# Eight-core decoder layer: order of gate products, place of the sample projections, and splitting of the sample state transfers

## The chip, the cores and the metric

The kernel runs as one program on the 8 cores of one Trainium2 chip. The cores form two dies (cores 0 to 3 and 4 to 7). The metric is the device time of the slowest core in microseconds (us), for one execution. The engines of a core are TensorE (PE, whose weight loads are shown apart as PEld), VectorE (DVE), ScalarE (ACT), GpSimd (POOL) and SyncE (SP), which here only issues transfers and waits.

## The reference

One layer of a decoder with two parallel branches, run over eight prompts of 2048 tokens and over 128 single-token samples that carry their own states:

```
h    = rmsnorm(x, g_mix) * (1 + scale_m) + shift_m            # scale, shift, gate from silu(c) @ w_ada
q, k, v, g_ret, x_lru, g_lru = split(h @ w_in)                # six blocks of 512 columns
o, s_ret  = retention(rotary(q), rotary(k) / sqrt(128), v)    # 4 heads of 128, chunks of 128 tokens
ret_out   = silu(g_ret) * groupnorm(o)
xc        = causal_dwconv(x_lru, width 4)
r, i      = sigmoid(xc @ w_r + b_r), sigmoid(xc @ w_i + b_i)  # 8 diagonal blocks
hl        = linear_recurrence(exp(-8 r softplus(-lam)), sqrt(1 - a^2) * i * xc)
x        += gate_m * (concat(ret_out, hl * gelu(g_lru)) @ w_out)
h         = rmsnorm(x, g_ffn) * (1 + scale_f) + shift_f
x        += gate_f * ((gelu(causal_dwconv(h @ w_up_conv, width 3)) * (h @ w_up_gate)) @ w_down)
y         = rmsnorm(x, g_final)
```

The samples go through the same with one token each. For a sample, retention is a product of its query with its own 4 x 128 x 128 state, and the state is then scaled, gets the outer product of key and value added, and is written out.

## The kernel before

Each core computes one prompt and 16 of the samples. **Phase 1** (up to `w_out`) is cut into 16 slots, `tau` = 0 to 15. Each slot takes one tile of 128 tokens through the input projection, and later steps of earlier tiles run beside it: the gates and the group norm of tile tau-1, the output projection of tile tau-5. The sample work is spread over the slots as "background" (`pe_bg`, `act_bg`, `dve_bg`, `pool_bg`). **Phase 2** is the feed-forward part, over four supertiles of 512 tokens. Its weights are asked for on POOL's queue from slot 14 on.

Each engine has a hand-written program, one function for a slot (`pe_slot`, `act_slot`, `dve_slot`, `pool_slot`, `sp_slot`), and executes it strictly in that order. Semaphores tie the engines together. PSUM has eight banks, 0 to 7, and each bank passes from use to use in a fixed order: the filling engine waits until the last use was read (`pe_fill`, on the semaphore `free<bank>`), and the reader waits for `full<bank>`.

A slot of PE, in order:

1. the two gate products of tile tau-1, `wr` into bank 5 and `wi` into bank 6 (`pe_L2`, L681 and L683), each a single product of 512 columns; bank 5 must first have been emptied of the last use by DVE (`modT`), bank 6 by ACT (`catr`, L1133)
2. the query and the key projection, the two "halves" of the query/key products (`pe_qk_half`; eight products each, all of them L655), into banks 0 and 1
3. retention of tile tau-1 (`pe_o_kv`), the LRU projection `pe_L1` (L672), the transposes of a later tile of x (`pe_x`, L647, which wait for POOL's `h`, L1862)
4. the value and the gate projection (L655, banks 0 and 1), the output projection `pe_O` (L801), transposes of retention, background, scores; in slots 10 to 13 also the samples' retention `pe_s_out` (L865) and `pe_skv` (L874)

From slot 11 on the order differs: query half, `pe_skv`, key half and then the gate products (in slots 14 and 15 the gate products go ahead of the key half).

ACT reads the gate products with a tanh each (`u`, L1089, then `ig`, L1091), later changes table for the gelu (L1115), and does the norm of tile tau-1 (`gn`, L1123), for which it waits for POOL's `nb` (L1944). `act_square` (L1074) squares a tile of x for its norm; POOL and DVE then scale the tile, and SP loads the next tile of x.

The six column blocks of `w_in` (`win0` to `win5`) are loaded at the start on POOL's queue. The sample projections of blocks 0 to 3 ("sp", L839, eight products with 16 rows of output) run in slots 1 to 4, and that of the LRU blocks 4 and 5 ("lg", L831, 64 products of 16 columns) in slot 2. DVE applies the rotary to the samples' queries and keys in `dve_s_rope` (six operations of the kind of L1648) in slots 2 and 5. POOL runs the samples' convolution `pool_s_conv` (nine operations, L2004 to L2012) in the background of slot 4.

The samples' retention states are 4 MB a core, worked on in four groups of four samples (1 MB, tile `s_S`) in slots 10 to 14. For group g, SP loads the whole tile in one transfer (`sp_load_S`), PE reads it, DVE updates one head after another (L1604), and SP stores the whole tile in one transfer (`sp_store_S`), which waits for the last head; the next load waits for that store. On SP's queue the load of x and other transfers of the slot stand behind these.

Of the kernel before, what the change touches and what calls it, by code (L numbers as in the profile page):

```python
# [77 lines left out]
class Fills:  # L78
# [595 lines left out]


def pe_L2(e, B, S, F, i):
    c = i % 4
# [2 lines left out]
    pe_fill(e, S, F, "5", "L2", i)  # L680
    e.matmul(B["ps5"][:, :], B["wr"][:, c, :], B["xcb"][:], start=True, stop=True).then_inc(S["full5"], 1)  # L681
    pe_fill(e, S, F, "6", "L2", i)
    e.matmul(B["ps6"][:, :], B["wi"][:, c, :], B["xcb"][:], start=True, stop=True).then_inc(S["full6"], 1)  # L683


def pe_slot(e, B, S, F, tau):
    T = tau
    if tau >= 11:
# [6 lines left out]
        pe_qk_half(e, B, S, F, T, 1)  # L695
        if tau < 14:
            pe_L2(e, B, S, F, tau - 1)
    else:
        if tau >= 1:
            pe_L2(e, B, S, F, tau - 1)  # L700
        if T != 1:
            pe_qk(e, B, S, F, T)
    if tau >= 1:
        pe_o_kv(e, B, S, F, tau - 1)
    if T == 0:
# [3 lines left out]
        pe_L1_half(e, B, S, F, 0, 1)  # L709
        pe_qkT(e, B, S, F, 0)  # L710
        pe_L1(e, B, S, F, 1)
    else:
# [8 lines left out]
        pe_in(e, B, S, F, T, j, B["ps" + bank]).then_inc(S["full" + bank], 1)  # L721
    if tau >= 5:
        pe_O(e, B, S, F, tau - 5)
    if tau == 2:
        pe_bg(e, B, S, F, tau)
        pe_retT(e, B, S, F, 0, ret_bank(0))
    else:
        if tau >= 2:
# [90 lines left out]
    i.then_inc(S["full" + bank], 1)  # L819


def pe_bg(e, B, S, F, tau):

    if tau in ADA_SLOT:
        pe_ada(e, B, S, F, ADA_SLOT[tau])
    if tau == 2:
        e.wait_ge(S["s_h"], 1)
        pe_fill(e, S, F, "5", "lg")
        for n in range(8):
            for kc in range(8):  # L830
                i = e.matmul(B["ps5"][:, n * NS:(n + 1) * NS], B["win%d" % (4 + n // 4)][:, kc, cols(n % 4)], B["s_hT"][:, kc, :],  # L831
                             start=kc == 0, stop=kc == 7)
        i.then_inc(S["full5"], 1)
    if 1 <= tau <= 4:
        j = tau - 1
        e.wait_ge(S["s_h"], 1)
        pe_fill(e, S, F, "3", "sp", j)
        for kc in range(8):
            i = e.matmul(B["ps3"][0:NS, :], B["s_hT"][:, kc, :], B["win%d" % j][:, kc, :], start=kc == 0, stop=kc == 7)  # L839
        i.then_inc(S["full3"], 1)  # L840
# [296 lines left out]
def act_slot(e, B, S, F, tau, c):  # L1137
# [26 lines left out]
    if tau == 2:
        act_bg(e, B, S, F, tau, c)
        act_catr(e, B, S, F, 0, ret_bank(0))
    else:
        if tau >= 2:
            act_catr(e, B, S, F, tau - 2, ret_bank(tau - 2))
        act_bg(e, B, S, F, tau, c)  # L1170


def act_bg(e, B, S, F, tau, c):
    if tau == 2:
        e.wait_ge(S["full5"], F.up("5", "lg"))
        e.activation(B["s_xl"][:].rearrange("p a b -> p (a b)"), B["ps5"][:, 0:4 * NS], AF.Copy).then_inc(S["s_xl"], 1)
        e.activation(B["s_gl"][:].rearrange("p a b -> p (a b)"), B["ps5"][:, 4 * NS:8 * NS], AF.Gelu_apprx_tanh
                     ).then_inc(S["free5"], 1)
    if 1 <= tau <= 4:
        j = tau - 1  # L1180
        e.wait_ge(S["full3"], F.up("3", "sp", j))
        e.activation(B["s_proj"][:, cols(j, 512)], B["ps3"][0:NS, :], AF.Copy).then_inc(S["free3"], 1)
# [784 lines left out]


def pool_bg(e, G, B, S, F, tau, c):
    if tau == 4:  # L1970
# [8 lines left out]


# [16 lines left out]
    i.then_inc(S["s_vg"], 1)  # L1997


def pool_s_conv(e, B, S, c):  # L2000
# [5 lines left out]
    n = c(e.tensor_tensor(B["s_xc"][:], B["s_xc"][:], over(V(B, "clb"), NS), ALU.add))
    for k in range(3):
        c(e.tensor_tensor(B["s_a"][:], B["s_cl"][:, :, k, :], over(w[:, :, k], NS), ALU.mult))
        e.wait_ge(S["pool"], c.n)
        n = c(e.tensor_tensor(B["s_xc"][:], B["s_xc"][:], B["s_a"][:], ALU.add))  # L2010
# [229 lines left out]
```

## Time and profile before

| what | value |
|---|---|
| three runs | 917.98, 919.70 and 925.79 us; median 919.7 us |
| profiled execution | 923.16 us; span of its slowest core (core 2) 921.5 us |
| spans of the other cores | 915.1 to 921.2 us |
| mean granted TensorE clock of the cores | 0.980 to 0.986 |
| PE busy | 819.6 us (89%) |
| DVE, ACT, POOL busy | 557.6 us (61%), 420.8 us (46%), 284.0 us (31%) |
| DMA | 111.03 MB moved, mean 120 GB/s |

In the rows on stretches of time, the busy times of PE, PEld, DVE, ACT and POOL carry the count of instructions in brackets, and after the granted clock (PEclk, a share of full speed) stand the mean busy share of the 16 DMA engines and GB/s. All views are of core 2. The span runs from the first instruction to the last; 1.66 us of the profiled execution lie outside it. A product's time is its busy time; "idle before" in brackets is how long its engine stood still ahead of it and what released it.

### The profile page before, as it was taken

How to read it: one execution, taken by the hardware profiler on the slowest of the kernel's cores; microseconds unless marked ns; L12 is line 12 of the kernel's file. 1: busy time of each engine (PE TensorE's matmuls, PEld its weight loads, DVE VectorE, ACT ScalarE, POOL GpSimd, SP SyncE). 2: the span in 40 equal slices, each digit the busy share in tenths (PEclk: the TensorE clock that was granted, in tenths of full speed). 3: DMA queues.
4: the chain of work that ended last, by engine and by line, in shares of the span. 5: the costliest groups of instructions: out<-in, count | busy, mean ns of one | idle time of the engine just before them, and what ended most of it. 6: DMA issues, size and time to landing. Idle time of an engine off the chain costs nothing.

```text
span 921.5 us, 16131 instructions; the slowest of 8 cores (915.1 to 921.5 us)
## 1 busy us (share of the span) xinstructions
PE 819.6 (89%) x5188; PEld 410.7 (45%) x5188; DVE 557.6 (61%) x995; ACT 420.8 (46%) x711; POOL 284.0 (31%) x403
## 2 busy tenths in 40 slices
PE   0557899899989899889999599999999999999996
PEld 0533454455444444444555254444444444444442
DVE  0064788788988687884555224766337763366634
ACT  3023978687875566672233113443225433243410
POOL 4222446665575455641121141120410104200000
PEclk9999999999999999999999899999999999999998
DMA  8999995448645667799999835000350002530011
GB/s 214 171 165 174 184 177 116 92 111 164 190 138 131 174 185 177 185 177 162 204 241 192 143 72 136 23 23 2 80 142 33 24 1 73 127 99 1 1 39 77
DMA packets 52448, 111.03 MB, mean 120 GB/s; under 512 B 10336, under 2 KB 20240, under 8 KB 51088
## 3 DMA queue, kind: packets, MB, share of 16 engines
q0 software_dynamic: 19824, 53.22, 36.9%
q1 hardware_dynamic: 32544, 56.80, 19.2%
q8 instruction: 44, 0.72, 0.3%
q14 instruction: 36, 0.29, 0.1%
HBM read 126.70 MB, written 21.84 MB: 161 GB/s over the span
## 4 chain that ended last, share of the span: by engine, by line
PE 61%; DMA 17%; DVE 9%; issue 5%; POOL 3%; ACT 2%; another core or an unknown queue 1%; DVEq 0%; SPq 0%; POOLq 0%; ACTq 0%
PE ps L956 17%; PE ps L930 13%; PE ps L926 13%; PE ps L655 6%; DMA sb_xr<-xp 4%; PE ps L801 4%; DMA sb_wada<-w_ada 4%; DMA sb_wdn_hi<-w_dn 4%; DMA sb_s_S<-st_ret 2%; PE ps L672 2%; PE ps L865 2%; DMA sb_xt<-x_scr 1%; DMA o_rets<-sb_s_S 1%; DMA x_scr<-sb_xr 1%; PE ps L647 1%
## 5 line engine op out<-in xcount | busy, mean ns | idle before, releaser
L930 PE MATMUL ps<-sb_hT,sb_wg 128*128 128x512 bf16 x704 | 166.3, 379 | 1.0 <-DVE sb_aT L1687 1.0
L926 PE MATMUL ps<-sb_hT,sb_wc 128*128 128x512 bf16 x704 | 166.3, 379 | 0.9 <-ACT sb_gn L1123 0.9
L1677 DVE SCALAR_TENSOR_TENSOR sb_ac<-ps,sb_vfm,sb_ac 128x511 f32<-128x511 f32 (+1 forms) x176 | 131.8, 749 | 54.0 <-ACT sb_ac L1222 37.5
L655 PE MATMUL ps<-sb_win,sb_hT 128*128 128x512 bf16 x512 | 122.5, 391 | 8.2 <-DMA sb_win<-w_in 5.9
L956 PE MATMUL ps<-sb_wdn_hi,sb_aT 128*128 128x512 bf16 x448 | 104.1, 384 | 7.6 <-DMA sb_wdn_hi<-w_dn 7.6
L930 PEld LDWEIGHTS ps<-sb_hT,sb_wg 128*128 128x128 bf16 x704 | 68.6, 98 | 84.8 <-issue 2.9
L926 PEld LDWEIGHTS ps<-sb_hT,sb_wc 128*128 128x128 bf16 x704 | 68.0, 98 | 81.0 <-issue 1.4
L1221 ACT ACTIVATE sb_ucar<-ps 128x2 f32<-128x2 f32 x88 | 15.2, 172 | 194.3 <-PE ps L926 194.1
L1862 POOL TENSOR_TENSOR sb_h<-sb_xt,sb_sh_row 128x1024 bf16<-128x1024 f32 x28 | 68.6, 2450 | 59.8 <-DVE sb_xt L1353 49.4
L1713 DVE TENSOR_TENSOR sb_yt<-ps,sb_gate_f 128x512 f32<-128x512 f32 x32 | 21.7, 690 | 105.6 <-PE ps L956 56.9
L655 PEld LDWEIGHTS ps<-sb_win,sb_hT 128*128 128x128 bf16 x512 | 49.2, 100 | 71.1 <-issue 22.7
L956 PEld LDWEIGHTS ps<-sb_wdn_hi,sb_aT 128*128 128x128 bf16 x448 | 44.2, 99 | 62.3 <-issue 10.8
L1222 ACT ACTIVATE sb_ac<-ps,sb_vfm 128x512 f32<-128x512 f32 x88 | 68.0, 773 | 0.1
L956 PE MATMUL ps<-sb_wdn_lo,sb_aT 128*128 128x512 bf16 x256 | 61.8, 385 | 3.0 <-ACT sb_f_us L1263 2.5
L672 PE MATMUL ps<-sb_hT,sb_win 128*128 128x512 bf16 x256 | 58.1, 379 | 3.3 <-DMA sb_win<-w_in 2.5
L1687 DVE TENSOR_TENSOR sb_aT<-sb_ac,ps 128x512 bf16<-128x512 f32 x88 | 59.6, 678 | 1.3 <-ACT sb_ac L1228 1.2
L1228 ACT ACTIVATE sb_ac<-sb_ac 128x512 f32<-128x512 f32 x88 | 55.3, 628 | 6.3 <-DVE sb_ac L1677 6.3
L2093 POOL TENSOR_SCALAR sb_ms<-sb_ss 128x1 f32<-128x1 f32 x16 | 3.0, 188 | 174.7 <-ACT sb_junk L1276 150.8
L1276 ACT ACTIVATE sb_junk<-sb_yt 128x1024 bf16<-128x1024 f32 x13 | 13.7, 1056 | 85.6 <-DMA sb_yt<-x_scr 51.1
L1079 ACT ACTIVATE sb_hT<-ps 128x1024 bf16<-128x1024 bf16 x32 | 33.0, 1030 | 42.8 <-PE ps L647 40.8
L1850 POOL TENSOR_SCALAR sb_ms<-sb_ss 128x1 f32<-128x1 f32 x32 | 7.8, 244 | 126.2 <-ACT sb_aT L1074 55.6
L1673 DVE TENSOR_TENSOR sb_ac<-sb_ac,sb_ubnd 128x2 f32<-128x2 f32 x66 | 10.5, 159 | 54.4 <-ACT sb_ac L1222 54.3
(252 smaller groups left out, 1265.8 us busy)
## 6 DMA issues: line engine op xcount, KB each, us to landing
sb_wada<-w_ada POOLq DMA_DIRECT2D x12, 1024.0 KB, 17.5
sb_tab<-c_rope SPq DMA_DIRECT2D x16, 512.0 KB, 8.7
sb_xt<-x_scr SPq DMA_DIRECT2D x16, 512.0 KB, 4.0
yp<-sb_yt SPq DMA_DIRECT2D x15, 512.0 KB, 4.6
sb_xt<-xp SPq DMA_DIRECT2D x12, 512.0 KB, 9.1
sb_win<-w_in POOLq DMA_DIRECT2D x6, 1024.0 KB, 56.0
sb_x1t<-xp POOLq DMA_DIRECT2D x12, 512.0 KB, 8.7
x_scr<-sb_x1t SPq DMA_DIRECT2D x12, 512.0 KB, 7.6
```

The source lines that it names most:

```text
L655: i = e.matmul(ps, hT[:, kc, cols(T % 4)], B["win%d" % j][:, kc, :], start=kc == 0, stop=kc == 7)
L672: m = e.matmul(B["ps" + bank][:, :], B["win%d" % j][:, kc, cols(c)], hT[:, kc, :], start=kc == 0, stop=kc == 7)
L801: i = e.matmul(B["ps" + bank][:, :], lhsT, B["wout"][:, kc, cols(cb, 512)], start=kc == 0, stop=kc == 7)
L926: i = e.matmul(B["ps" + bu][:, :], wc[:, c, kc, :], B["hT0"][:, kc, :], start=kc == 0, stop=kc == 7)
L930: i = e.matmul(B["ps" + bg][:, :], wg[:, c, kc, :], B["hT0"][:, kc, :], start=kc == 0, stop=kc == 7)
L956: i = e.matmul(B["ps" + bank][:, :], B["aT"][:, m, cols(t)], wdn(B, m)[:, cols(cb, 512)], start=m == 0, stop=m == NFF - 1)
L1079: e.activation(norm_out(B, T)[:, :, cols(T % 4)], B["ps5"][:, :].bitcast(BF16).rearrange("p (k t) -> p k t", k=8), AF.Copy).then_inc(S["fr ...
L1222: e.activation(B["ac%d" % (m % 3)][:], B["ps" + bu][:, :], AF.Identity, bias=B["vfm"][:, cfb + m:cfb + m + 1], scale=B["vfm"][:, cfw + m * ...
L1228: e.activation(B["ac%d" % ((m - 1) % 3)][:], B["ac%d" % ((m - 1) % 3)][:], AF.Gelu_apprx_tanh).then_inc(S["u_gelu"], 1)
L1677: i = e.scalar_tensor_tensor(ac[:, sh:512], B["ps" + bu][:, 0:512 - sh], B["vfm"][:, o:o + 1], ac[:, sh:512], ALU.mult, ALU.add)
L1687: e.tensor_tensor(B["aT"][:, m - 1, :], B["ac%d" % ((m - 1) % 3)][:], B["ps" + bg][:, :], ALU.mult).then_inc(S["free" + bg], 1)
L1862: e.tensor_tensor(B["h"][:], B["xt"][:], B["sh_row"][:], ALU.add).then_inc(S["hh"], 1)
```

## The change

- **Gate products.** In slots 2 to 10, PE's order becomes `wr`, query half, `wi`, key half, where it was `wr`, `wi`, query half, key half.
- **Sample projections.** Those of blocks 0 and 1 and the LRU one move from the background of slots 1 and 2 into slot 0, between the LRU projection of tile 1 and the value projection of tile 0. They go to banks 7, 5 and 4. ACT's copies of them (and the gelu of the LRU one) move to slot 0, ahead of `act_square` of tile 5. In slot 2, ACT's `catr` goes ahead of `act_square`.
- **Samples' rotary.** Both move into slot 1 of DVE, ahead of the convolution.
- **Samples' convolution.** Its nine operations are cut into four parts, one each in slots 5 to 8, ahead of `pool_rs`.
- **State transfers.** Each 1 MB store becomes four stores of 256 KB, one for each head, each waiting for its own head. Each load becomes four loads of 256 KB in two halves (heads 0 and 1, heads 2 and 3); a half waits for the two stores of the same heads, and PE waits for each half by itself.

```diff
 def sp_slot(e, G, B, S, F, tau):
...
     if 11 <= tau <= 13:
-        e.wait_ge(S["d_So"], 16 * (tau - 10))
-        sp_load_S(e, G, B, S, tau - 10)
+        for half in range(2):
+            e.wait_ge(S["d_So" + "ab"[half]], 32 * (tau - 10))
+            sp_load_S(e, G, B, S, tau - 10, half)
     if tau + 5 < NT + 4:
         sp_load_x(e, G, B, S, tau + 5)
...
 def sp_store_S(e, G, B, S, F, g):
-    e.wait_ge(S["free4"], F.up("4", "skv", g, 3))
-    e.dma_start(out=G["o_rets"][4 * g:4 * g + 4].rearrange("b h k v -> k b h v"), in_=B["s_S"][:]).then_inc(S["d_So"], 16)
+    for h in range(4):
+        bank = SKV_BANK[h]
+        e.wait_ge(S["free" + bank], F.up(bank, "skv", g, h))
+        e.dma_start(out=G["o_rets"][4 * g:4 * g + 4, h].rearrange("b k v -> k b v"), in_=B["s_S"][:, :, h, :]
+                    ).then_inc(S["d_So" + "ab"[h // 2]], 16)
...
+def sp_load_S(e, G, B, S, g, half):
+    for h in (2 * half, 2 * half + 1):
+        e.dma_start(out=B["s_S"][:, :, h, :], in_=G["st_ret"][4 * g:4 * g + 4, h].rearrange("b k v -> k b v")
+                    ).then_inc(S["d_S" + "ab"[half]], 16)
...
 def pe_slot(e, B, S, F, tau):
...
+    elif tau >= 2:
+        for half in range(2):
+            pe_L2_half(e, B, S, F, tau - 1, half)
+            pe_qk_half(e, B, S, F, T, half)
...
         pe_L1(e, B, S, F, 1)
+        pe_s_proj(e, B, S, F, 0)
+        pe_s_lru(e, B, S, F)
+        pe_s_proj(e, B, S, F, 1)
...
-    if tau == 2:
-        pe_bg(e, B, S, F, tau)
-        pe_retT(e, B, S, F, 0, ret_bank(0))
-    else:
-        if tau >= 2:
-            pe_retT(e, B, S, F, tau - 2, ret_bank(tau - 2))
-        pe_bg(e, B, S, F, tau)
+    if tau >= 2:
+        pe_retT(e, B, S, F, tau - 2, ret_bank(tau - 2))
+    pe_bg(e, B, S, F, tau)
...
 def pe_s_out(e, B, S, F, g):
-    e.wait_ge(S["d_S"], 16 * (g + 1))
...
     for h in range(4):
+        if h % 2 == 0:
+            e.wait_ge(S["d_S" + "ab"[h // 2]], 32 * (g + 1))
...
 (act_slot)
     if T == 0:
         act_L1(e, B, S, F, 1)
+        act_s_proj(e, B, S, F, 0)
+        act_s_lru(e, B, S, F)
+        act_s_proj(e, B, S, F, 1)
         act_square(e, B, S, F, 5, B["h"][:])
...
 (dve_slot)
+    if tau == 1:
+        for j in range(2):
+            dve_s_rope(e, B, S, F, j, c)
     if T != 1:
         dve_conv(e, B, S, F, T, c)
...
-    if tau == 2:
-        dve_s_rope(e, B, S, F, 0, c)
-    if tau == 5:
-        dve_s_rope(e, B, S, F, 1, c)
...
 (pool_slot)
+    if 5 <= tau <= 8:
+        pool_s_conv(e, B, S, tau - 5, c)
     if tau >= 1:
         pool_rs(e, B, S, F, tau - 1, c)
...
 (pool_bg)
-    if tau == 4:
-        pool_s_conv(e, B, S, c)
```

## Rows read from the trace of the kernel before

**Rows 1.** Stretches (slots 5, 6, feed-forward start): length, busy by engine, clock, DMA.
```profile
158.90:183.10 24.20, 19.82 (x141) 9.82 (x137) 18.97 (x38) 15.76 (x24) 15.90 (x29) 0.93 0.53 107
183.10:200.70 17.60, 17.36 (x134) 9.28 (x135) 15.24 (x31) 14.68 (x21) 9.67 (x14) 1.00 0.47 121
380.00:525.00 145.00, 131.31 (x1021) 67.00 (x1020) 80.27 (x141) 55.16 (x105) 39.19 (x48) 0.97 1.04 186
```

**Rows 2.** PE in order of time, slots 0 to 2: start, duration, idle before.
```profile
81.27 1.89 PE L655 MATMUL ps<-sb_win,sb_hT 128*128 128x512 bf16 x8 [1.10 <-DMA sb_win<-w_in]
87.93 3.21 PE L655 MATMUL ps<-sb_win,sb_hT 128*128 128x512 bf16 x8 [4.77 <-DMA sb_win<-w_in]
...
119.09 1.79 PE L831 MATMUL ps<-sb_s_hT,sb_win 128*128 128x16 bf16 x64 [0.50 <-ACT sb_hT L1079]
120.81 3.08 PE L839 MATMUL ps<-sb_win,sb_s_hT 128*16 128x512 bf16 x8
```

**Rows 3.** DVE in order of time, slots 1 and 2.
```profile
98.33 0.06 DVE L1362 MEMSET sb_u<- 128x1 f32 x1 [3.18 <-ACT sb_u L1102]
...
120.72 0.41 DVE L1648 TENSOR_TENSOR sb_s_m<-sb_s_proj,sb_s_rot 16x256 f32<-16x256 f32 x1
...
125.58 0.68 DVE L1531 SCALAR_TENSOR_TENSOR sb_sg<-sb_sg,ps 128x512 f32<-128x512 f32 x1
```

**Rows 4.** ACT in order of time: two squares, slots 0 and 2.
```profile
80.99 1.08 ACT L1074 ACTIVATE sb_h<-sb_xt 128x1024 bf16<-128x1024 f32 x1
...
103.64 1.05 ACT L1074 ACTIVATE sb_h<-sb_xt 128x1024 bf16<-128x1024 f32 x1
```

**Rows 5.** Line L683 (`wi`) in slots 2 to 10: releasers, us, times.
```profile
  ACT sb_catr L1133: 0.9, 3
```

**Rows 6.** Line L1115 (gelu) on ACT in slots 2 to 10, likewise.
```profile
  PE ps L672: 5.5, 6
```

**Rows 7.** POOL in order of time, slots 4 to 6.
```profile
161.57 0.30 POOL L2004 TENSOR_TENSOR sb_s_xc<-sb_s_xl,sb_vfm 128x64 f32<-128x64 f32 x1
...
165.82 0.24 POOL L2012 CAST sb_s_xcb<-sb_s_xc 128x64 bf16<-128x64 f32 x1
...
168.79 2.33 POOL L1862 TENSOR_TENSOR sb_h<-sb_xt,sb_sh_row 128x1024 bf16<-128x1024 f32 x1
...
193.04 1.03 POOL L1940 TENSOR_TENSOR sb_rs<-sb_vpe,sb_nhalf 128x4 f32<-128x4 f32 x1 [3.33 <-DVE sb_vpe L1430]
```

**Rows 8.** PE in order of time, slot 5.
```profile
171.37 0.61 PE L647 MATMUL ps<-sb_identb,sb_h 128*128 128x128 bf16 x8 [3.54 <-POOL sb_h L1862]
...
172.26 5.30 PE L655 MATMUL ps<-sb_win,sb_hT 128*128 128x512 bf16 x16
```

**Rows 9.** PE in order of time, slots 11 to 14.
```profile
302.11 5.32 PE L865 MATMUL ps<-sb_s_S,sb_s_QM 128*16 128x128 f32 x32 [3.68 <-DMA sb_s_S<-st_ret]
...
350.21 3.65 PE L865 MATMUL ps<-sb_s_S,sb_s_QM 128*16 128x128 f32 x32 [1.16 <-DMA sb_s_S<-st_ret]
...
377.54 0.59 PE L683 MATMUL ps<-sb_xcb,sb_wi 128*128 128x512 bf16 x1 [2.93 <-ACT sb_catr L1133]
377.92 3.31 PE L655 MATMUL ps<-sb_win,sb_hT 128*128 128x512 bf16 x8
```

**Rows 10.** Chain that ended last, in order of time: start, duration.
```profile
284.89 6.45 DMA o_rets<-sb_s_S
...
340.84 9.02 DMA sb_s_S<-st_ret
...
362.18 13.39 DMA sb_xt<-x_scr
```

**Rows 11.** DVE in order of time, slot 11.
```profile
281.14 1.29 DVE L1604 SCALAR_TENSOR_TENSOR sb_s_S<-sb_s_S,ps 128x512 f32<-128x512 f32 x2 [0.62 <-DVE sb_s_proj L1594]
```

**Rows 12.** Transfers by line: count, KB each, median us to landing.
```profile
yp<-sb_yt SPq DMA_DIRECT2D x2, 256.0 KB, 2.0
```

**Rows 13.** PE in order of time, the wait in the feed-forward part.
```profile
519.87 3.57 PE L956 MATMUL ps<-sb_wdn_hi,sb_aT 128*128 128x512 bf16 x8 [7.62 <-DMA sb_wdn_hi<-w_dn]
```

More of the change, by code:

```diff
@@ L392, in sp_program @@
     e.wait_ge(S["d_rp"], 16)
-    e.wait_ge(S["d_So"], 64)
+    e.wait_ge(S["d_Soa"], 128)
+    e.wait_ge(S["d_Sob"], 128)
     e.wait_ge(S["d_yp0"], 16 * 8)
@@ L422, in sp_slot @@
         e.wait_ge(S["s_prod"], 1)
-        sp_load_S(e, G, B, S, 0)
+        for half in range(2):
+            sp_load_S(e, G, B, S, 0, half)
     if 11 <= tau <= 13:
-        e.wait_ge(S["d_So"], 16 * (tau - 10))
-        sp_load_S(e, G, B, S, tau - 10)
+        for half in range(2):
+            e.wait_ge(S["d_So" + "ab"[half]], 32 * (tau - 10))
+            sp_load_S(e, G, B, S, tau - 10, half)
     if tau + 5 < NT + 4:
@@ L676, in pe_L2, with pe_L2_half @@
 def pe_L2(e, B, S, F, i):
-    c = i % 4
+    for half in range(2):
+        pe_L2_half(e, B, S, F, i, half)
+def pe_L2_half(e, B, S, F, i, half):
+    bank, w = (("5", "wr"), ("6", "wi"))[half]
     e.wait_ge(S["d_wri"], 32)
     e.wait_ge(S["xcb"], i + 1)
[L680 to L683, printed above, removed]
+    pe_fill(e, S, F, bank, "L2", i)
+    e.matmul(B["ps" + bank][:, :], B[w][:, i % 4, :], B["xcb"][:], start=True, stop=True).then_inc(S["full" + bank], 1)
 def pe_slot(e, B, S, F, tau):
@@ L697, in pe_slot @@
             pe_L2(e, B, S, F, tau - 1)
-    else:
[L699 to L702, printed above, removed]
+    elif tau >= 2:
+        for half in range(2):
+            pe_L2_half(e, B, S, F, tau - 1, half)
+            pe_qk_half(e, B, S, F, T, half)
+    elif T == 1:
+        pe_L2(e, B, S, F, 0)
+    else:
+        pe_qk(e, B, S, F, T)
     if tau >= 1:
@@ L819, in pe_sum, with pe_s_proj, pe_s_lru @@
     i.then_inc(S["full" + bank], 1)
+SP_BANK = ["7", "4", "3", "3"]
+def pe_s_proj(e, B, S, F, j):
+    bank = SP_BANK[j]
+    e.wait_ge(S["s_h"], 1)
+    e.wait_ge(S["d_win%d" % j], 16)
+    pe_fill(e, S, F, bank, "sp", j)
+    for kc in range(8):
+        i = e.matmul(B["ps" + bank][0:NS, :], B["s_hT"][:, kc, :], B["win%d" % j][:, kc, :], start=kc == 0, stop=kc == 7)
+    i.then_inc(S["full" + bank], 1)
+def pe_s_lru(e, B, S, F):
+    e.wait_ge(S["s_h"], 1)
+    pe_fill(e, S, F, "5", "lg")
+    for n in range(8):
+        for kc in range(8):
+            i = e.matmul(B["ps5"][:, n * NS:(n + 1) * NS], B["win%d" % (4 + n // 4)][:, kc, cols(n % 4)], B["s_hT"][:, kc, :],
+                         start=kc == 0, stop=kc == 7)
+    i.then_inc(S["full5"], 1)
 def pe_bg(e, B, S, F, tau):
@@ L825, in pe_bg @@
         pe_ada(e, B, S, F, ADA_SLOT[tau])
-    if tau == 2:
[L827 to L840, printed above, removed]
+    if tau in (3, 4):
+        pe_s_proj(e, B, S, F, tau - 1)
     if tau == 9:
@@ L1161, in act_slot, with act_s_proj, act_s_lru @@
     e.activation(B["sg%d" % (T % 2)][:], B["ps1"][:, :], AF.Tanh, scale=0.5).then_inc(S["tg"], 1)
+    if tau == 2:
+        act_catr(e, B, S, F, 0, ret_bank(0))
     if 1 <= tau < NT - 1:
         act_square(e, B, S, F, tau + 5, B["h"][:])
[L1164 to L1170, printed above, removed]
-def act_bg(e, B, S, F, tau, c):
[L1174 to L1182, printed above, removed]
+    if tau >= 3:
+        act_catr(e, B, S, F, tau - 2, ret_bank(tau - 2))
+    act_bg(e, B, S, F, tau, c)
+def act_s_proj(e, B, S, F, j):
+    bank = SP_BANK[j]
+    e.wait_ge(S["full" + bank], F.up(bank, "sp", j))
+    e.activation(B["s_proj"][:, cols(j, 512)], B["ps" + bank][0:NS, :], AF.Copy).then_inc(S["free" + bank], 1)
+def act_s_lru(e, B, S, F):
+    e.wait_ge(S["full5"], F.up("5", "lg"))
+    e.activation(B["s_xl"][:].rearrange("p a b -> p (a b)"), B["ps5"][:, 0:4 * NS], AF.Copy).then_inc(S["s_xl"], 1)
+    e.activation(B["s_gl"][:].rearrange("p a b -> p (a b)"), B["ps5"][:, 4 * NS:8 * NS], AF.Gelu_apprx_tanh
+                 ).then_inc(S["free5"], 1)
+def act_bg(e, B, S, F, tau, c):
+    if tau in (3, 4):
+        act_s_proj(e, B, S, F, tau - 1)
     if tau == 8:
@@ L1517, in dve_slot @@
         dve_fin(e, B, S, F, tau - 1, c)
-    if tau == 2:
-        dve_s_rope(e, B, S, F, 0, c)
-    if tau == 5:
-        dve_s_rope(e, B, S, F, 1, c)
     if tau in BG_EARLY:
@@ L1643, in dve_s_rope @@
     e.wait_ge(S["d_rot"], 16)
-    e.wait_ge(S["free3"], F.up("3", "sp", j))
+    e.wait_ge(S["free" + SP_BANK[j]], F.up(SP_BANK[j], "sp", j))
     x = h4(B["s_proj"][:, cols(j, 512)])
@@ L1976, in pool_bg @@
         e.tensor_tensor(B["s_rs4"][:], B["s_vpe"][:], B["nhalf"][0:NS, 0:4], ALU.pow).then_inc(S["s_pow"], 1)
-        e.wait_ge(S["d_So"], 64)
+        e.wait_ge(S["d_Soa"], 128)
+        e.wait_ge(S["d_Sob"], 128)
         pool_load_up_kind(e, G, B, S, 4, "c", "w_upc")
@@ L1997, in pool_s_masks, with pool_s_conv @@
     i.then_inc(S["s_vg"], 1)
-def pool_s_conv(e, B, S, c):
+def pool_s_conv(e, B, S, part, c):
     w = V(B, "clw").rearrange("p (c k) -> p c k", k=4)
-    e.wait_ge(S["d_sst"], 32)
-    e.wait_ge(S["s_xl"], 1)
-    n = c(e.tensor_tensor(B["s_xc"][:], B["s_xl"][:], over(w[:, :, 3], NS), ALU.mult))
-    e.wait_ge(S["pool"], n)
[L2006 to L2010, printed above, removed]
+    if part == 0:
+        e.wait_ge(S["d_sst"], 32)
+        e.wait_ge(S["s_xl"], 1)
+        n = c(e.tensor_tensor(B["s_xc"][:], B["s_xl"][:], over(w[:, :, 3], NS), ALU.mult))
+        e.wait_ge(S["pool"], n)
+        c(e.tensor_tensor(B["s_xc"][:], B["s_xc"][:], over(V(B, "clb"), NS), ALU.add))
+        return
+    k = part - 1
+    e.wait_ge(S["pool"], c.n)
+    n = c(e.tensor_tensor(B["s_a"][:], B["s_cl"][:, :, k, :], over(w[:, :, k], NS), ALU.mult))
+    e.wait_ge(S["pool"], n)
+    n = c(e.tensor_tensor(B["s_xc"][:], B["s_xc"][:], B["s_a"][:], ALU.add))
+    if k == 2:
         e.wait_ge(S["pool"], n)
-    e.tensor_copy(B["s_xcb"][:], B["s_xc"][:]).then_inc(S["s_xc"], 1)
+        e.tensor_copy(B["s_xcb"][:], B["s_xc"][:]).then_inc(S["s_xc"], 1)
 def pool_load_up(e, G, B, S, k):
```

4 lines of the change are left out of this document (1 added, 3 removed).

## The prediction

> **What bounds the kernel now.** I read the page first: the matrix engine is busy 89% of the span, so most of what the change can give lies in the time in which that engine stands still, or runs at its lower clock, in phase 1. The view by stretches shows how far one slot differs from the next though both carry nearly the same work [rows 1]: slot 6 takes 17.60 us with 17.36 us of PE busy, at full clock, and is bound by PE; slot 5 takes 24.20 us with the clock at 0.93. So the change is worth the sum of the waits that it takes out of slots that lie above 17.6 us, plus the half-clock work behind them. Then I read PE in order of time and looked at each wait of more than 0.2 us and at what ended it: weights in slot 0 [rows 2], POOL in slot 5 [rows 8], the state transfers and ACT in slots 11 to 14 [rows 9]. Last I read the other engines around these places [rows 3, 4, 7, 11] and the chain [rows 10], to see what the moved work lands on.
>
> The profiled execution took 923.16 us, 3.5 us over the median of 919.7 us. The sum is made in its rows; the gain is taken off both.
>
> **Slots 0 to 3: sample projections and rotary.** PE waits 1.10 and 4.77 us for weights in slot 0, 5.87 us in all [rows 2]. The three projections that move there are priced by eight products at full clock, 1.89 us each for two of them, and by the 1.79 us of the LRU one: 5.57 us [rows 2]. They fit, with 0.3 us to spare, and cost nothing there; if the weights came at once, they would cost the 5.57 us. Two things are given back. The value/gate half after the long wait ran at half clock, 3.21 us against 1.89 us; with PE at work until then I take 1.3 us. And slot 2 loses the LRU and the second projection, 1.79 + 3.08 = 4.9 us of PE [rows 2], and DVE loses one rotary, six operations of 0.41 us = 2.5 us [rows 3]. The next slot's key half waits for DVE's product at 125.58 us, which stands behind both [rows 3], so it comes between 2.5 and 4.9 us earlier; I take the middle, 3.7 us. What slot 1 loses (one more projection) I count at nothing, because the wait that follows it would take it up. The two rotaries, 5.0 us in slot 1, go into a wait of DVE of 3.18 us that ends at 98.33 us [rows 3]; the other 1.8 us push DVE's work of a slot whose PE end is set by ACT's norm, and I count them at nothing too.
>
> On ACT, the square of tile 5, which began at 80.99 us, now stands behind the LRU copy and gelu, so it begins some 5 us later, and so does the next load of x, which hangs on it on SP's queue. The next square came 22.65 us after this one [rows 4]; 5 us less leaves 17.6 us, the length of an undisturbed slot [rows 1] in which the same steps fit. So it costs nothing. Sum for slots 0 to 3: **5.0 us**, bounds 3.8 and 6.2.
>
> **Gate products.** Between `wr` and `wi` goes a query half of 1.89 us [rows 2]. PE's work is the same and the key half ends no later. The wait of `wi` for ACT's emptying of bank 6 came to 0.9 us in three of the nine slots [rows 5]; it falls under the query half. The wait of `wr` for bank 5 stays. So **0.9 us** are gained. On the other side, ACT's second tanh can start later by up to that half, 1.9 us. ACT's cover is its own wait ahead of the gelu table load, 5.5 us over six of the nine slots, 0.9 us each [rows 6], and in slot 6 it is busy for 14.68 of 17.60 us [rows 1]. I count the delay at nothing. The bound, if what is over the cover reaches PE in those six, is 6 x (1.9 - 0.9) = 6 us lost.
>
> **Samples' convolution.** In slot 4 it is one lump on POOL, from 161.57 to 166.06 us, 4.5 us [rows 7]. POOL's `h` for the transposes of slot 5 starts behind it, at 168.79 us, and PE waits 3.54 us for it; the 16 products after it take 5.30 us where two times eight at full clock take 3.78 us [rows 2, 8]. That is 5.1 us at the least; the whole excess of slot 5 over slot 6 is 6.6 us [rows 1]. I take **6.0 us**. The four parts lie ahead of POOL's `rs` in slots 5 to 8, where it waits 3.33 us for DVE in slot 6 [rows 7]; a part of two or three operations of about 0.5 us (4.5 us over nine) fits. Without that wait each part would delay the norm by 1 to 1.5 us.
>
> **State transfers.** Before, the store of a group waits for all four heads. Heads 0 and 1 were updated by 282.43 us [rows 11], the store began at 284.89 us and took 6.45 us [rows 10]. In slot 11 PE then waited 3.68 us for the load and did the products in 5.32 us instead of 3.65 us [rows 9], 5.35 us in all. With the stores by head, the first half can start 2.46 us earlier, the low bound; that loads run beside stores of the other half, and PE starts on half the tile, must give the rest. I take **4.5 us**, nearer to the upper end, because two things beside the early start act in the same direction. Slot 13's wait was 1.16 us [rows 9]: **0.6 us**, bounds 0 and 1.2. In slot 14 `wi` waited 2.93 us for ACT and the key half ran 1.4 us longer than at full clock [rows 9]. The load of x that ACT wants stood behind the state's transfers on SP and took 13.39 us [rows 10]. I take half of the 4.35 us, **2.1 us**, bounds 0 and 4.35. SP waits in line four times where it waited once; behind it are the loads of x and of the rotary table and a store, and they were behind the whole store before.
>
> **Sum.** 5.0 + 0.9 + 6.0 + 4.5 + 0.6 + 2.1 = 19.1 us. In the feed-forward start the DMA engines are saturated (1.04) and PE waits 7.62 us for the last weights [rows 1, 13]. The weights are asked for from slot 14 on, so this stretch moves with everything before; of slot 14's gain I take half off, 1.0 us. Net **18.1 us**: 905.1 us on the profiled execution, 901.6 us on the median. The lower bounds add up to 5.3 us (914 us), the upper ones to 24.6 us (895 us).
>
> **The rivals.**
>
> *State pieces bring nothing.* The pieces end when the whole ended. Then 4.5 + 0.6 + 1.1 us are lost: 907.8 us. The DMA engines have to move the same bytes; against it speaks that the store starts after the slowest head.
>
> *The feed-forward weights set the time.* If their transfers end at the same moment whatever phase 1 does, PE's wait of 7.62 us [rows 13] grows by the gain: 919.7 us. For it speaks the share of 1.04 over 145 us [rows 1]; against it, that POOL issues them in slots that all come earlier.
>
> *ACT becomes the bound.* If the later `wi` is handed on in full in nine slots, 9 x 1.9 = 17.1 us are lost and the 0.9 us not gained: 919.6 us; the reordering then does the opposite of hiding a wait. Against it, ACT's spare time in slot 6 [rows 1].
>
> *Slower: pieces pay in series.* A 256 KB store landed in 2.0 us at the quiet end of the kernel [rows 12]. If every piece pays that and then its quarter of the measured whole, 6.45 and 9.02 us [rows 10], a store is 3.6 us and a load 4.3 us, and eight one after another 31.5 us against 15.5 us: 16 us more for each of the three groups that load behind a store, 48 us, less the 11.9 us gained elsewhere, so 956 us. It decides from about 2.4 us a piece in series (15.5 us plus 4.0 us gained elsewhere per group, over eight). Against it: the pieces of one half are issued together and nothing makes them wait for each other.
>
> The Trainium skill, page "DMA: Bandwidth & Descriptors", sections "Anatomy of one DMA" and "Rules for kernel authors", speaks against this part of the change: a transfer has a fixed share of about 2.0 us beside bytes over 436 GB/s, and 1 MiB or more is wanted for bandwidth. By an estimate from that page, a piece takes 2.6 us, and eight in series 21 us against 8.8 us for two whole ones, which would add 12 us a group. The trace's whole transfers take longer than that page's price, 6.45 and 9.02 us [rows 10], so the shared engines, not the fixed part, seem to set them here.
>
> **How the numbers follow.** Forecast 901.6 us, chance 0.62; pieces bring nothing, 907.8 us, 0.18; weights set the time, 919.7 us, 0.10; ACT, 919.6 us, 0.05; slower, 956 us, 0.05. The range takes the forecast's bounds and the first rival, 894 to 914 us, and leaves out 0.20. About 1% is what a measurement of this kernel can tell from no change, 9.2 us: the first two cases are faster than 910.5 us but for their worst bounds, for which I take off 0.03; the next two are within it. So 0.77, 0.18 and 0.05.
>
> **What would show it.** Right: no wait above 1 us for weights in slot 0 [rows 2]; slot 5 near 18 us with no wait for POOL's `h` [rows 8]; slot 11's wait for the state [rows 9] under 1.5 us; `wi` without a wait for `catr` [rows 5], and no new wait of PE for ACT in slots 3 to 10; the wait for the last weights [rows 13] within 2 us of 7.62 us. Wrong: state pieces that land one after another, a longer wait in the feed-forward part, or slots 6 to 10 longer than before because ACT or POOL now come late.

## The result and the profile after

The changed kernel took 911.75 us in the median of 8 runs (909.39 upwards), the kernel before 919.55 us in 8. The ratio is 0.9897 (95% interval 0.9877 to 0.9918), so 9.5 us were gained (7.5 to 11.3). One run in which a die ran at a lower clock is left out of the ratio. The forecast was 901.6 us, 18.1 us gained, range 894 to 914 us: the way was right, the gain about half. The time lies in the range, but nearer to the first rival's 907.8 us than to the forecast, and not for that rival's reason, since the state pieces did bring a gain (below).

The profiled execution took 910.28 us, the span of its slowest core (again core 2) 908.5 us. By stretches of core 2 (columns as in rows 1), slots 5 and 6:

```profile
153.58:173.00 19.42, 18.00 (x139) 9.42 (x137) 16.63 (x32) 15.86 (x25) 13.24 (x21) 1.00 0.64 137
173.00:190.70 17.70, 17.39 (x135) 9.30 (x135) 15.41 (x31) 14.78 (x21) 10.32 (x16) 1.00 0.49 120
```

Slot 5 lost 4.8 of its 24.20 us and slot 6 is as before [rows 1]. PE in order of time, slots 0, 5, 11 and 14:

```profile
79.67 1.89 PE L844 MATMUL ps<-sb_win,sb_s_hT 128*16 128x512 bf16 x8
81.49 1.77 PE L853 MATMUL ps<-sb_s_hT,sb_win 128*128 128x16 bf16 x64
83.20 1.89 PE L844 MATMUL ps<-sb_win,sb_s_hT 128*16 128x512 bf16 x8
85.02 3.63 PE L663 MATMUL ps<-sb_win,sb_hT 128*128 128x512 bf16 x16
...
162.28 0.61 PE L655 MATMUL ps<-sb_identb,sb_h 128*128 128x128 bf16 x8 [0.53 <-POOL sb_h L1892]
...
289.06 3.65 PE L889 MATMUL ps<-sb_s_S,sb_s_QM 128*16 128x128 f32 x32 [0.64 <-ACT sb_hT L1103]
...
361.00 0.38 PE L694 MATMUL ps<-sb_xcb,sb_wi 128*128 128x512 bf16 x1 [2.10 <-ACT sb_catr L1157]
```

The waits for weights in slot 0 [rows 2], for POOL in slot 5 [rows 8] and for the state in slot 11 [rows 9] are gone or small, as forecast. The wait of `wi` in slot 14 is not: 2.10 us where it was 2.93 us [rows 9]. The releasers of the gate products (now one line, L694) in slots 2 to 10 no longer name `catr` [rows 5]:

```profile
  DVE sb_modT L1365: 1.4, 4
  ACT sb_hT L1103: 0.8, 2
```

The state's pieces by issuing line (median to landing), and the waits for the feed-forward weights:

```profile
sb_s_S<-st_ret SPq DMA_DIRECT2D x16, 256.0 KB, 6.6
o_rets<-sb_s_S SPq DMA_DIRECT2D x16, 256.0 KB, 3.0
```

```profile
  DMA sb_wdn_lo<-w_dn: 6.8, 1
  DMA sb_wdn_hi<-w_dn: 6.7, 1
```

The pieces run side by side: in slot 11 the four stores are issued between 271.89 and 274.9 us, each as its head is done, and take 3.0 to 4.7 us each; the last lands at 278.5 us, 6.6 us after the first issue, for what took 6.45 us in one transfer [rows 10]. They don't pay in series.

The first of the two waits for weights is new on this core. In the kernel before, PE waited 7.62 us for `wdn_hi` [rows 13] and stood still for only 2.46 us, for ACT, ahead of the products with `wdn_lo`. So the two waits are 13.6 us where they were 10.1 us.

What is new stands in slot 3, on DVE and POOL:

```profile
121.98 3.07 DVE L1384 SCALAR_TENSOR_TENSOR sb_xt<-sb_xt,sb_rstd,sb_gs_row 128x1024 f32<-128x1024 f32 x1 [0.86 <-POOL sb_rstd L1882]
```

```profile
121.82 0.84 POOL L1867 DMA_DIRECT2D sb_wada<-w_ada  x1
122.68 1.28 POOL L1958 TENSOR_TENSOR sb_catl<-sb_xc,sb_gl 128x512 bf16<-128x512 f32 x1
125.26 2.37 POOL L1892 TENSOR_TENSOR sb_h<-sb_xt,sb_sh_row 128x1024 bf16<-128x1024 f32 x1 [1.30 <-DVE sb_xt L1384]
```

DVE's scaling of a tile of x, ahead of POOL's `h`, takes 3.07 us instead of the 1.28 us that it takes in slot 3 before, where `catl` had ended 1.4 us ahead of it. It does so in slots 2, 3 and 5 of the changed kernel, and only in slot 2 of the one before. In each of these it starts 0.16 or 0.17 us behind the issue of a load of ada weights on POOL. In slot 3 PE then waits for POOL's `h`, which it did not before. DVE in slot 3 before, and PE in slot 3 after:

```profile
126.91 1.28 DVE L1353 SCALAR_TENSOR_TENSOR sb_xt<-sb_xt,sb_rstd,sb_gs_row 128x1024 f32<-128x1024 f32 x1
```

```profile
127.87 0.61 PE L655 MATMUL ps<-sb_identb,sb_h 128*128 128x128 bf16 x8 [1.33 <-POOL sb_h L1892]
```

### The profile page after: what moved, and what is told of

Same layout as the page of the kernel before. It is cut to its first block, busy times and chain, and to the rows that moved or that the text cites. A ratio compares the mean times of both kernels' runs of the same rounds, so it can differ in the third digit from the quotient of the medians.

```text
span 908.5 us, 16209 instructions; the slowest of 8 cores (901.5 to 908.5 us)
## 1 busy us (share of the span) xinstructions
PE 815.8 (90%) x5188; PEld 409.3 (45%) x5188; DVE 560.5 (62%) x995; ACT 420.8 (46%) x711; POOL 285.2 (31%) x403
## 4 chain that ended last, share of the span: by engine, by line
PE 61%; DMA 16%; DVE 10%; issue 6%; POOL 3%; ACT 2%; DVEq 0%; SPq 0%; POOLq 0%; ACTq 0%
PE ps L980 15%; PE ps L950 14%; PE ps L954 14%; PE ps L663 6%; PE ps L814 4%; DMA sb_xr<-xp 4%; DMA sb_wada<-w_ada 4%; DMA sb_wdn_hi<-w_dn 4%; DMA sb_xt<-x_scr 2%; PE ps L680 2%; PE ps L889 2%; DVE sb_m L1418 1%; DMA sb_tab<-c_rope 1%; DMA x_scr<-sb_xr 1%; POOL sb_h L1892 1%
## 5 line engine op out<-in xcount | busy, mean ns | idle before, releaser
L1880 POOL TENSOR_SCALAR sb_ms<-sb_ss 128x1 f32<-128x1 f32 x32 | 7.5, 233 | 124.7 <-ACT sb_aT L1098 51.2
L1384 DVE SCALAR_TENSOR_TENSOR sb_xt<-sb_xt,sb_rstd,sb_gs_row 128x1024 f32<-128x1024 f32 x28 | 41.1, 1470 | 8.8 <-POOL sb_rstd L1882 8.5
```

The source lines that it names most:

```text
L1384: e.scalar_tensor_tensor(x[:], x[:], B["rstd"][:, T % 4:T % 4 + 1], B["gs_row"][:], ALU.mult, ALU.mult).then_inc(S["hs"], 1)
```

## The experiments

Ratios are to the kernel before on the same chip, with the 95% interval where the runs gave one. Where a slot's length is given "in the mean of the cores", it runs from PE's scores (L760; L773 in the changed kernel) of one slot to those of the next, averaged over the eight cores of one trace.

**Each part alone.** Four kernels: the kernel before with one part of the diff each, as it stands above (`gates_alone`, `samples_alone` with the rotaries, `conv_alone`, `state_alone`).

> The kernel before with the new order of gate products alone (wr, query half, wi, key half in slots 2 to 10). By the forecast's term: 0.9 us gained (ratio 0.999), wi without a wait for catr, slots 3 to 10 no longer than before. Rival, that the later second tanh takes back what the other parts give: 2 to 5 us lost (ratio 1.002 to 1.005), and DVE's scan or POOL's h late in the slots where ACT had no wait of its own.

> The kernel before with the sample projections in slot 0 and both rotaries in slot 1 alone. By the forecast's term: 5.0 us gained (3.8 to 6.2), ratio 0.9945. Rival, that the square of tile 5 that now stands behind the sample copies makes the next loads of x late: 2.5 us less, seen as a wait of ACT's square for the load of x in slot 3 and a gain that falls from about 7 us at the start of slot 3 to about 4.5 us at the start of slot 4.

> The kernel before with the samples' convolution in four parts alone. By the forecast's term: 6.0 us gained (5.1 to 6.6), ratio 0.9935, all of it in slot 5. Rival, that part of slot 5's excess has another cause (the rotary that DVE still does there in this kernel): 4 to 5 us and a slot 5 of 19 us or more.

> The kernel before with the state transfers split alone. By the forecast's terms: 6.2 us net (4.5 + 0.6 + 2.1 less 1.0), ratio 0.993. First rival, that the feed-forward weights take it back: 5 us gained at the first scores of slot 15, 2 to 3 us less at the first product of the down projection. Second rival, that the pieces pay in series: slower.

| part | forecast, us | ratio | gained, us |
|---|---|---|---|
| gate products | 0.9 | 0.9990 (0.9973 to 1.0007) | 0.9 (-0.6 to 2.5) |
| sample projections, rotaries | 5.0 | 0.9973 (0.9959 to 0.9986) | 2.5 (1.3 to 3.8) |
| convolution | 6.0 | 0.9985 (0.9967 to 1.0004) | 1.4 (-0.4 to 3.0) |
| state transfers | 6.2 net | 0.9963 (0.9944 to 0.9981) | 3.4 (1.7 to 5.1) |
| sum, and all together | 18.1 | 0.9897 | 8.2; together 9.5 |

Three of the four terms were too large; none had the wrong sign. The intervals of the gate products and of the convolution include no gain at all, so for these two the slots of the traces say more than the time. With the convolution alone, the wait for POOL in slot 5 is gone, but another comes a slot later. PE and then DVE of that kernel:

```profile
179.50 0.42 PE L683 MATMUL ps<-sb_xcb,sb_wi 128*128 128x512 bf16 x1 [2.14 <-DVE sb_modT L1334]
```

```profile
158.65 0.69 DVE L1527 TENSOR_TENSOR sb_PT<-ps,sb_maskT 128x512 bf16<-128x512 f32 x1
...
177.98 0.41 DVE L1654 TENSOR_TENSOR sb_s_proj<-sb_s_m,sb_s_m 16x256 f32<-16x256 f32 x1
178.72 0.28 DVE L1342 COPY sb_s_sq<-ps 8x128 f32<-8x128 f32 x1 [0.34 <-DVE sb_s_proj L1654]
178.93 0.21 DVE L1334 TENSOR_TENSOR sb_modT<-ps,sb_vfm 128x68 f32<-128x68 f32 x1
179.06 0.67 DVE L1527 TENSOR_TENSOR sb_PT<-ps,sb_maskT 128x512 bf16<-128x512 f32 x1
...
198.57 0.69 DVE L1527 TENSOR_TENSOR sb_PT<-ps,sb_maskT 128x512 bf16<-128x512 f32 x1
```

The second rotary, which DVE still does in slot 5 here, ends at 178.39 us; bank 5, which the next `wr` wants, is emptied (`modT`) only behind it. (The record of `wr` is missing on this core, so the wait stands at `wi`; on core 5 it stands at `wr`, 1.92 us.) From one mask product (`sb_PT`, one a slot) to the next, slots 5 and 6 take 20.41 and 19.51 us.

**The rotary out of slot 5.** `conv_rope` is `conv_alone` with

```diff
-    if tau == 5:
+    if tau == 3:
         dve_s_rope(e, B, S, F, 1, c)
```

> The kernel before with the samples' convolution in four parts and the second rotary moved from slot 5 to slot 3. With the convolution alone slot 5 took 20.4 us and slot 6 19.5 us. Theory, that DVE's rotary was next late behind POOL's lump: slots 5 and 6 together take 37.5 us or less against 39.9 us with the convolution alone and 41.3 us before, no wait of the gate product for DVE in slot 6, ratio 0.995 to 0.996. Rival, that something else in slots 5 and 6 is next late (the transfers of ada weights, ACT): 39 us or more, ratio 0.998.

```profile
157.60 0.69 DVE L1527 TENSOR_TENSOR sb_PT<-ps,sb_maskT 128x512 bf16<-128x512 f32 x1 [0.15 <-PE ps L760]
176.50 0.67 DVE L1527 TENSOR_TENSOR sb_PT<-ps,sb_maskT 128x512 bf16<-128x512 f32 x1
194.41 0.69 DVE L1527 TENSOR_TENSOR sb_PT<-ps,sb_maskT 128x512 bf16<-128x512 f32 x1
```

Slots 5 and 6 take 36.8 us, against 39.9 us with the convolution alone: shown, the rotary was next late behind POOL's lump. The time moved to a ratio of 0.9969 (0.9947 to 0.9991), 2.9 us; slots 5 and 6 are 4.2 us shorter than before in the mean of the cores (36.8 against 41.0 us), and slots 3 and 4, where the rotary now is, 0.9 us longer (35.4 against 34.5 us).

With the gate products alone, slots 3 and 4 together are 1.6 us shorter than before in the mean of the cores (33.0 against 34.5 us) and slot 5 is 1.5 us longer (24.6 against 23.1 us), so that nothing is left at its end. PE waits longer for POOL's `h` there, 4.59 us on core 2 against 3.54 us [rows 8]. In the full change, where POOL's lump is gone, slot 5 does not grow (see `no_gates`). Why it grows with the gate products alone was not tried.

**The kernel before, once more.**

> The kernel before, unchanged, once more, for a second trace of it. In the first trace slot 0's first weighted scores came 2.2 us later (mean over the cores) than in three kernels whose slot 0 is unchanged, and a further 2 us or more was lost in the feed-forward start. Theory, that the profiled execution of before was a slow draw at its transfers, so that part of the waits from which the forecast took its gain is not there in the middle run: this trace has its slot 0 at 88.5 to 90 us where the first had 91.2 us, and its mean span over the cores is 3 us or more under 919.0 us. Rival, that the changed code makes the start earlier: slot 0 at 91.2 us again, span near 919 us.

PE of core 2 and of core 7 in slot 0, and who released the state's products on core 2:

```profile
84.56 1.89 PE L655 MATMUL ps<-sb_win,sb_hT 128*128 128x512 bf16 x8 [3.96 <-DMA sb_win<-w_in]
```

```profile
85.25 3.57 PE L655 MATMUL ps<-sb_win,sb_hT 128*128 128x512 bf16 x8 [3.93 <-DMA sb_win<-w_in]
```

```profile
  DMA sb_s_S<-st_ret: 0.8, 1
```

The median span of die 0 (cores 0 to 3) is 912.8 us here at a mean clock of 0.983, and 920.2 us in the first trace at 0.982. On core 2 the first trace waits 5.87 us for weights in slot 0 [rows 2], this one 3.96 us; in the mean of the cores it is 5.5 and 4.1 us, and 4.4 to 4.7 us in `gates_alone`, `conv_alone`, `state_alone` and `conv_rope`, whose slot 0 is that of before. Core 2 is the only core of the second trace whose eight products behind this wait take 1.89 us, at a granted clock of 1.00. On the other seven they take 2.5 to 3.6 us (core 7: clock 0.50), so the lower clock there was no draw. The waits for the state are 4.84 us [rows 9] against 0.8 us; over the eight cores they are 0 to 5.3 us in the first trace, 2.9 us in the mean, 0.8 to 4.6 us and 2.3 us in the second, and nothing in the changed kernel. The forecast's rows were thus a late draw of its transfers. That core 2 is the slowest of eight because it drew long waits is likely, not shown.

**The square of tile 5 first.** `square_first` puts it ahead of ACT's sample copies again:

```diff
         act_L1(e, B, S, F, 1)
+        act_square(e, B, S, F, 5, B["h"][:])
         act_s_proj(e, B, S, F, 0)
         act_s_lru(e, B, S, F)
         act_s_proj(e, B, S, F, 1)
-        act_square(e, B, S, F, 5, B["h"][:])
```

> The changed kernel with ACT's square of tile 5 ahead of its copies of the sample projections in slot 0, as it was before the change. Theory, that the late square makes each next load of x late until slot 3: no wait of ACT's square for the load in slot 3, and DVE's scaling no longer behind the load of ada weights there; slot 3 is 1.5 to 2.5 us shorter (ratio to before 0.988). Rival, that the load is hidden as the forecast had it and slot 3's loss has another cause: no change (0.990).

This theory fell. ACT's square in slot 3 still waits for its load, and the scaling is as slow:

```profile
119.17 1.06 ACT L1098 ACTIVATE sb_h<-sb_xt 128x1024 bf16<-128x1024 f32 x1 [1.62 <-DMA sb_xt<-xp]
```

```profile
121.54 3.07 DVE L1384 SCALAR_TENSOR_TENSOR sb_xt<-sb_xt,sb_rstd,sb_gs_row 128x1024 f32<-128x1024 f32 x1 [1.68 <-POOL sb_rstd L1882]
```

Its time, 919.8 us beside 925.44 us for the kernel before, came without an interval and settles nothing by itself.

**POOL's load of ada weights later**, behind `h`, in slots 2 to 5 (`ada_later`, and the same kernel again as `ada_again`, on another chip, beside the changed kernel again, `after_again`); in `cat_later` POOL's `catl` goes there too, in slots 2, 3 and 5. `ada_later` is

```diff
-    if tau in ADA_LOAD:
+    if tau in ADA_LOAD and tau >= 6:
         pool_load_ada(e, G, B, S, F, ADA_LOAD[tau])
...
         pool_shift(e, B, S, F, tau + 4)
+    if tau in ADA_LOAD and tau < 6:
+        pool_load_ada(e, G, B, S, F, ADA_LOAD[tau])
```

and `cat_later` on top of that:

```diff
-    if tau >= 2:
+    if tau >= 2 and tau not in (2, 3, 5):
         pool_cat(e, B, S, F, tau - 2)
...
         pool_shift(e, B, S, F, tau + 4)
+    if tau in (2, 3, 5):
+        pool_cat(e, B, S, F, tau - 2)
```

> The changed kernel with POOL's loads of ada weights of slots 2 to 5 issued behind its h instead of at the slot's start. Theory: DVE's scaling of the tile of x takes 3.07 us instead of 1.28 us where it starts just behind the issue of such a load, in slots 2, 3 and 5 of the changed kernel and only in slot 2 of the one before; with the load elsewhere it takes 1.28 us in all of them, slots 3 and 5 get 1.5 to 1.8 us shorter each, and the kernel 2.5 to 4 us faster than the changed one (ratio to before 0.986 to 0.988). Rival, that POOL's cast of catl beside it makes it slow: still 3.07 us and no gain (0.990).

> The changed kernel, unchanged, once more, as the measure for the three others on the same chip and for a second trace of it: ratio to before 0.988 to 0.992, DVE's scaling of the tile of x 3.07 us in slots 2, 3 and 5.

> The kernel with POOL's loads of ada weights of slots 2 to 5 behind its h, once more, beside the changed kernel on the same chip. Its trace had the scaling at 2.21 us, ending 1.1 us after the end of POOL's catl, as it had in the changed kernel. Theory, that DVE's scaling stands still until POOL's load issue and catl are through: 2.5 to 4 us under the changed kernel (three slots by 0.87 us and what hangs on them), ratio to before 0.986 to 0.988. Rival, that the gain seen in its trace was a draw of the run: within 1 us of the changed kernel.

> As the last, with POOL's catl too behind its h in slots 2, 3 and 5. Theory, that catl is what holds DVE's scaling: it takes 1.28 us in these slots, each 0.9 us shorter, and the kernel 2 to 3 us faster than with the loads alone moved (ratio to before 0.983 to 0.985). Rival, that catl comes too late for its reader or delays POOL's rs: the scaling takes 1.28 us, but the slots get no shorter.

DVE and POOL in slot 3 of `ada_again`, then DVE of `cat_later` (core 2):

```profile
119.19 2.21 DVE L1384 SCALAR_TENSOR_TENSOR sb_xt<-sb_xt,sb_rstd,sb_gs_row 128x1024 f32<-128x1024 f32 x1 [0.52 <-POOL sb_rstd L1882]
```

```profile
119.05 1.27 POOL L1960 TENSOR_TENSOR sb_catl<-sb_xc,sb_gl 128x512 bf16<-128x512 f32 x1
```

```profile
119.41 1.28 DVE L1384 SCALAR_TENSOR_TENSOR sb_xt<-sb_xt,sb_rstd,sb_gs_row 128x1024 f32<-128x1024 f32 x1 [0.99 <-POOL sb_rstd L1882]
```

3.07 us with the load's issue and `catl` beside it, 2.21 us with `catl` alone, 1.28 us with neither. The expectation of `ada_later`, 1.28 us, was wrong: `catl` holds DVE without the issue, too. From the mask product of slot 1 to that of slot 5, core 2 took 71.4 us in the changed kernel, 68.2 us in `ada_again` and 68.8 us in `cat_later`; in the mean of the eight cores it is 70.8 us (70.6 us in the second trace), 68.1 and 68.0 us. So about 2.7 us came back with the load; that `catl` went too gave nothing in these slots, as the rival said. In time, on one chip: changed kernel 911.18 us, ratio 0.9898 (0.9870 to 0.9927); `ada_again` 909.80 us, 0.9884 (0.9858 to 0.9911); `cat_later` 908.94 us, 0.9883 (0.9852 to 0.9913). Both have a lower median than either kernel; the intervals overlap the changed kernel's, so the time alone doesn't settle it, and the 1.4 us by which `ada_again` is under the changed kernel lie between the theory's 2.5 to 4 us and the rival's 1 us. `ada_later` had 915.07 us beside 925.44 us for the kernel before.

**The full change without the gate products** (`no_gates`: `pe_slot` with the old order):

> The changed kernel with the old order of the gate products (wr, wi, query half, key half). By the forecast's term: 0.9 us slower than the changed kernel, the wait of wi for catr back in slots 3 to 5, slots 6 to 10 as they are. Rival, that the later second tanh costs more than the wait: 0.5 to 2 us faster than the changed kernel, most of it in slot 5, which took 24.7 us with the gates alone and 23.3 us before.

911.63 us, 0.9902 (0.9874 to 0.9931), beside 911.18 us: 0.4 us, which can't be told from nothing. The traces tell more: in the mean of the cores slot 4 takes 17.6 us with the old order and 16.9 us with the new one, and slot 5 takes 18.9 us with either. The wait for `catr` is back, 1.5 us in two slots (core 5, the slowest here):

```profile
  ACT sb_catr L1154: 1.5, 2
```

## Why the prediction was right or wrong, point by point

The time lies in the range and the sign is right. The sum was twice too large, and the range held only because it took in the lower bounds and the first rival.

- **Gate products, 0.9 us:** borne out in what can be seen. The wait is gone, and the old order costs 0.4 us in time and 0.7 us in slot 4. In the full change ACT's later tanh costs nothing that can be measured; the rival in which ACT becomes the bound fell.
- **Slots 0 to 3, 5.0 us: mis-sized, it measured 2.5 us.** Three steps failed.
  - "They fit, with 0.3 us to spare" was read from the slowest core of one trace with late weights. The moved projections take 5.35 us (79.67 to 85.02 us); the wait is 4.1 us in the mean of the cores of the second trace and 4.4 to 4.7 us in the four kernels with the same slot 0, so 0.7 to 1.3 us of them lie on the path. The 1.3 us for the lower clock did come: the 16 products behind the moved ones take 3.63 us, at a granted clock of 1.00. The two together leave little. The scores of slot 0 begin at 87.9 and 87.6 us in the two traces of the changed kernel, at 87.6 to 88.6 us in those five traces, and at 90.5 us in the first one (means of the cores).
  - The key half's wait for DVE, from which the low bound of 2.5 us came, is not in the trace: in slot 3 before, the 16 products run through from 125.72 us in 3.61 us. Slot 2 got shorter by 4.8 us, about the whole 4.9 us of its moved work and more than the 3.7 us taken (22.6 and 22.9 us in the two traces of before, 18.1 and 17.8 us after, in the mean of the cores).
  - Slot 3's work was taken as unchanged, and half of that was lost there: 19.4 us where it took 16.9 and 17.3 us. On core 2 PE waits 2.7 us in slot 3 for POOL, DVE and ACT, where it waited 0.2 us. About 1.0 us of the loss came back in `ada_again` (18.4 us), so DVE's slow scaling is part of the cause; the rest stays open. That the late square of tile 5 costs nothing stands: without it the wait and the slow scaling are still there.
- **Convolution, 6.0 us: mis-sized, it measured 1.4 us alone.** The wait for POOL went as forecast. The step that failed is what is late next, which the forecast did not name: DVE's second rotary, in slot 5 itself, worth 3.1 us over slots 5 and 6 (39.9 against 36.8 us on core 2). In the mean of the cores slots 5 and 6 take 41.0 us before, 39.5 us with the convolution alone, 41.5 us with the rotary out alone (`samples_alone`) and 36.7 us in the full change, which does both. This fits that the parts together (9.5 us) give more than their sum alone (8.2 us), though the intervals of the times can't tell the two sums apart. Part of the term was the slow core as well: slot 5's excess over slot 6 is 6.6 us in [rows 1], and 5.2 and 4.9 us in the mean of the cores of the two traces of before. The scaling behind POOL's load then kept slot 5 about 0.9 us longer than in `ada_again` (18.93 against 18.07 us between mask products).
- **State transfers, 6.2 us net: mis-sized, it measured 3.4 us.** The mechanism holds: no core waits for the state any more, and the rivals (nothing gained; pieces in series) fell. The 5.35 us of slot 11 were those of one core in one execution; in the mean the waits for the state were 2.3 to 2.9 us. In slot 14 only 0.8 of the 2.1 us came on core 2; in the mean of the cores the wait of `wi` is 3.1 and 2.2 us in the two traces of before and 2.0 and 1.6 us after. How much is due to the earlier start and how much to loads that run beside stores was not separated. The price that the prediction took from the Trainium skill, page "DMA: Bandwidth & Descriptors", section "Anatomy of one DMA", is that page's fit for transfers issued by GpSimd. These are SP's, and in series they did not run: 6.6 us for four stores.
- **Feed-forward weights, -1.0 us: too small.** The forecast looked only at the last weights and took back half of slot 14's gain alone. That wait was 7.62 us on core 2 [rows 13] and is 6.7 us, but with the new wait for `wdn_lo` PE stands still for 3.5 us more in all on this core: the longer wait that the forecast named as a sign of being wrong. From the mask product of slot 15 to the product behind the last weights it takes 126.8 and 124.7 us in the two traces of before, 123.7 to 125.4 us in the five kernels with parts of the change, and 127.2 and 126.2 us in the changed kernel (means of the cores). So 1 to 3 us were given back against all but the first trace. The rival in which the weights pin the end fell: on core 2 that product starts 12.0 us earlier.

## What to carry to other kernels

A wait in one profiled execution is a draw, and the page shows the slowest core: before a wait for a transfer enters a sum, read it on all cores and, where it can be had, in a second trace. When a late engine is cured, ask in the same slot which other engine would be late next, and look at what the earlier start makes run side by side, for a vector operation that comes to lie beside a GpSimd operation can lose part of the gain (here 0.9 to 1.8 us each time). Where transfers were asked for behind the part that got shorter, read all the waits for them, not only the last.

## What the runs showed of the hardware that was not expected

The 128x1024 scaling on DVE, with both tensors in SBUF, takes 1.28 us by itself, 2.21 us when POOL's `catl` began 0.14 us before it, and 3.07 us when POOL's load issue began 0.16 us before it with `catl` behind. In both slow cases it ends 1.1 us after `catl` does (125.05 against 123.96 us; 121.40 against 120.32 us), which fits that it stood still rather than ran slower. The Trainium skill, page "SBUF — State Buffer", section "Who interferes with whom", has the rule for the first: a DVE instruction with two SBUF inputs contends with a GpSimd instruction that reads SBUF, the pair of ports that they share is an exclusive lock, and the order of issue decides who waits. The trace agrees with that for `catl` ahead of the scaling.

In the changed kernel `catl` began 0.70 us after the scaling, and yet the scaling ended after it. The load's issue ahead of both has a part in this, as `ada_again`, where it is gone, gives 0.86 us back. But the issue by itself holds nothing, and with `catl` behind it does not always. Slots 4 and 7 of the changed kernel (core 2):

```profile
139.06 1.27 DVE L1384 SCALAR_TENSOR_TENSOR sb_xt<-sb_xt,sb_rstd,sb_gs_row 128x1024 f32<-128x1024 f32 x1
139.27 2.19 POOL L1958 TENSOR_TENSOR sb_catl<-sb_xc,sb_gl 128x512 bf16<-128x512 f32 x1
...
193.82 0.91 POOL L1964 DMA_DIRECT2D sb_x1t<-xp  x1 [0.30 <-issue]
193.99 1.27 DVE L1384 SCALAR_TENSOR_TENSOR sb_xt<-sb_xt,sb_rstd,sb_gs_row 128x1024 f32<-128x1024 f32 x1
```

In slot 7 the scaling starts 0.17 us behind the issue of a load of x, with nothing of POOL's behind it until 195.49 us, and takes its 1.27 us. In slot 4 it starts 0.65 us behind the issue of ada weights (138.41 us) and 0.21 us ahead of `catl`; here it is `catl` that takes 2.19 us instead of 1.28 us. So in slot 3 the scaling seems to wait for `catl`, and in slot 4 `catl` for the scaling; what decides between them, and what the issue does to it, is not shown.
